# Position bias read from two rows of SBUF instead of from a scratch tensor in memory

### Which function is being tuned?

```python
def swa_attention(q, k, v, rel_bias, sinks):
    ...
    s = jnp.einsum('bnqgrd,bnkgd->bngrqk', qb, kk).astype(jnp.float32) * (SWA_HD ** -0.5)
    qi = jnp.arange(BLOCK)[:, None]
    kj = jnp.arange(2 * BLOCK)[None, :]
    dist = qi + BLOCK - kj
    bias = rel_bias.astype(jnp.float32)[t5_bucket(dist)]
    bias = jnp.transpose(bias, (2, 0, 1)).reshape(G, R, BLOCK, 2 * BLOCK)
    band = (dist >= 0) & (dist < WINDOW)
    ...
    s = jnp.where(valid[None, :, None, None], s + bias, -jnp.inf)
    ...
```

### What was edited?

TensorE makes the rows with the four heads of a group side by side: value n of head r of the group stands at place 4n + r. That takes eight matmuls of 128 columns, each writing every fourth element of PSUM, in place of one of 256 columns. ScalarE copies two rows of 1024 values to SBUF, one for each group, into space that `kvs` and `ckv` use later. ScalarE then issues two transfers from SBUF to SBUF: partition p of a group gets one run of 768 values (3 KB) from place 4p of its group's row. The scratch tensor, its write and SyncE's wait for it are dropped. The bias now has the heads innermost, and VectorE reads it with a step of four elements.

```diff
-        rows_sb, _ = sb("rows_sb", DIST)
...
+        rows_sb, _ = sb("rows_sb", DIST * RS, kvs_at)
...
-        bias = sb("bias", RS * KW)[0].rearrange("p (r n) -> p r n", r=RS)
+        bias, _ = sb("bias", RS * KW)
+        bias_of = bias.rearrange("p (n r) -> p r n", r=RS)
...
-        skew = nc.dram_tensor("skew", [HS, DIST], F32)
...
             sp.wait_ge(mss_ready, 1)
             load(4)
-            sp.wait_ge(rows_out, 16)
-
-            for g in range(GS):
-                sp.dma_start(bias[TOK * g:TOK * g + TOK, :, :],
-                             bass.AP(skew, RS * g * DIST, [[1, TOK], [DIST, RS], [1, KW]])).then_inc(bias_in, 16)
             load(6)
...
-            pe.matmul(bank(6, 0, DIST)[0:HS, :], rel[0:BUCKETS + 1, :], hot[0:BUCKETS + 1, :],
-                      start=True, stop=True).then_inc(rows_ready, 1)
+            for n in range(2):
+                for r in range(RS):
+                    last = pe.matmul(bank(6 - n)[0:GS, r::RS], rel[0:BUCKETS + 1, r::RS], hot[0:BUCKETS + 1, P * n:P * n + P],
+                                     start=True, stop=True)
+            last.then_inc(rows_ready, 1)
...
             act.wait_ge(rows_ready, 1)
-            act.activation(rows_sb[0:HS, :], bank(6, 0, DIST)[0:HS, :], ACT.Copy).then_inc(rows_copied, 1)
-            act.wait_ge(rows_copied, 1)
-            act.dma_start(skew.ap(), rows_sb[0:HS, :]).then_inc(rows_out, 16)
+            for n in range(2):
+                act.activation(rows_sb[0:GS, 512 * n:512 * n + 512], bank(6 - n)[0:GS, :], ACT.Copy).then_inc(rows_copied, 1)
+            act.wait_ge(rows_copied, 2)
+            for g in range(GS):
+                row = rows_sb[g:g + 1, :]
+                act.dma_start(bias[TOK * g:TOK * g + TOK, :],
+                              bass.AP(row.tensor, row.offset, [row.ap[0], [RS, TOK], [1, KW * RS]])).then_inc(bias_in, 16)
...
             dve.wait_ge(bias_in, 32)
-            dve.tensor_tensor(bias[:, :, 0:OWN], bias[:, :, 0:OWN],
+            dve.tensor_tensor(bias_of[:, :, 0:OWN], bias_of[:, :, 0:OWN],
                               mla_mask[:, 0:OWN].unsqueeze(1).broadcast_to([P, RS, OWN]),
                               ALU.add).then_inc(bias_done, 1)
...
-                dve.scalar_tensor_tensor(p_swa[:, 2 * n:2 * n + 2, :].rearrange("p r n -> p (r n)"), bank(n, 0, 2 * KW),
-                                         DS ** -0.5, bias[:, 2 * n:2 * n + 2, :].rearrange("p r n -> p (r n)"),
+                dve.scalar_tensor_tensor(p_swa[:, 2 * n:2 * n + 2, :], bank(n, 0, 2 * KW).rearrange("p (r n) -> p r n", r=2),
+                                         DS ** -0.5, bias_of[:, 2 * n:2 * n + 2, :],
                                          ALU.mult, ALU.add).then_inc(ss_added, 1)
```

More of the change, by code:

```diff
@@ L168, in hybrid_layer @@
         x_own, _ = sb("x_own", HALF)
-        kvs = sb("kvs", 2 * 2 * GS * DS)[0].rearrange("p (t n) -> p t n", t=2)
+        kvs, kvs_at = sb("kvs", 2 * 2 * GS * DS)
+        kvs = kvs.rearrange("p (t n) -> p t n", t=2)
         ckv = sb("ckv", KT * KVL)[0].rearrange("p (t n) -> p t n", t=KT)
+        rows_sb, _ = sb("rows_sb", DIST * RS, kvs_at)
         kr = sb("kr", KT * ROPE)[0].rearrange("p (t f n) -> p t f n", t=KT, f=2)
@@ L267, in hybrid_layer @@
         ones_set = sem("ones_set")
-        rows_ready, rows_copied, rows_out, bias_in, bias_done = (
-            sem("rows_ready"), sem("rows_copied"), sem("rows_out"), sem("bias_in"), sem("bias_done"))
+        rows_ready, rows_copied, bias_in, bias_done = (
+            sem("rows_ready"), sem("rows_copied"), sem("bias_in"), sem("bias_done"))
         mrs_spread, xrs_spread = sem("mrs_spread"), sem("xrs_spread")
@@ L525, in _ @@
             last.then_inc(own_turned, 1)
-            pe.wait_ge(rows_copied, 1)
+            pe.wait_ge(rows_copied, 2)
             pe.wait_ge(mask_step, 1)
```

### What did one profiled run look like?

One profiled execution on the slowest core, in us unless ns is written; L12 is line 12 of the kernel. 1 busy time (PEld: TensorE's weight loads), 2 busy tenths in 40 slices (PEclk: granted clock), 3 DMA queues, 4 the chain that ended last, 5 costly groups with the idle time before them and its releaser, 6 DMA issues.

```text
span 228.4 us, 2587 instructions; the slowest of 8 cores (226.5 to 228.4 us)
## 1 busy us (share of the span) xinstructions
PE 194.3 (85%) x1073; PEld 104.6 (46%) x1073; DVE 67.7 (30%) x131; ACT 55.5 (24%) x111; POOL 5.4 (2%) x12
## 2 busy tenths in 40 slices
PE   7899999999899999999997999986766566639681
PEld 7599988999333645475332333321212121113120
DVE  0278589945311584744202020110001000010001
ACT  2287399701311253324111120010100010001001
POOL 1000000010200000000000000000000000000000
PEclk9999999999999999999999999999999999999999
DMA  6999999999999999999999999999999999999951
GB/s 111 258 382 309 336 339 357 320 282 397 343 339 327 339 350 353 339 347 347 336 341 329 350 310 357 334 351 351 346 349 343 330 350 337 346 334 354 273 196 46
DMA packets 10052, 73.31 MB, mean 321 GB/s; under 512 B 1280, under 2 KB 2217, under 8 KB 3642
## 3 DMA queue, kind: packets, MB, share of 16 engines
q1 hardware_dynamic: 9792, 72.98, 94.8%
q10 hardware_dynamic: 250, 0.18, 0.3%
HBM read 72.88 MB, written 0.27 MB: 320 GB/s over the span
## 4 chain that ended last, share of the span: by engine, by line
PE 49%; DMA 40%; SPq 4%; DVE 3%; issue 1%; ACT 1%; POOLq 0%; DVEq 0%
DMA ring<-w_down 29%; PE ps L421 23%; DMA ring<-w_q 6%; PE ps L441 5%; DMA ring<-w_mk 5%; PE ps L443 5%; PE ps L442 4%; SPq L383 2%; PE ps L747 2%; SPq L338 1%; SPq L340 1%; DVE w_lo L1022 1%; PE ps L733 1%; PE ps L435 1%; PE ps L692 1%
## 5 line engine op out<-in xcount | busy, mean ns | idle before, releaser
L421 PE MATMUL ps<-ring,h2T 128*64 128x512 f32 x128 | 29.9, 599 | 8.4 <-DMA ring<-w_up 8.1
L421 PE MATMUL ps<-ring,uT 128*64 128x512 f32 x96 | 23.2, 603 | 12.3 <-DMA ring<-w_down 11.6
L421 PE MATMUL ps<-ring,own 128*64 128x512 f32 x128 | 29.4, 598 | 0.7 <-DMA ring<-w_q 0.7
L421 PEld LDWEIGHTS ps<-ring,h2T 128*64 128x64 f32 x128 | 8.9, 136 | 26.5 <-issue 22.6
L1274 DVE TENSOR_SCALAR u<-ps,rs 128x512 f32<-128x512 f32 x4 | 3.0, 751 | 58.3 <-PE ps L421 58.3
L996 ACT ACTIVATE uT<-ps 128x512 f32<-128x512 f32 x4 | 2.4, 597 | 70.6 <-PE ps L806 70.6
L421 PEld LDWEIGHTS ps<-ring,uT 128*64 128x64 f32 x96 | 6.3, 136 | 28.0 <-issue 14.6
L421 PEld LDWEIGHTS ps<-ring,own 128*64 128x64 f32 x128 | 8.4, 136 | 15.8 <-issue 15.0
L1022 DVE TENSOR_TENSOR w_lo<-ring,w_hi 128x1024 fp32r<-128x1024 f32 (+1 forms) x12 | 13.4, 1154 | 4.2 <-ACT w_hi L854 4.2
L854 ACT ACTIVATE w_hi<-ring 128x1024 fp32r<-128x1024 f32 (+1 forms) x12 | 11.5, 997 | 8.1 <-PE ps L443 5.3
L421 PE MATMUL ps<-ring,oT 128*64 128x512 f32 x48 | 11.0, 598 | 0.5 <-issue 0.5
(11 more groups left out here) (223 smaller groups left out, 260.0 us busy)
## 6 DMA issues: line engine op xcount, KB each, us to landing
ring<-w_up SPq DMA_DIRECT2D x16, 1024.0 KB, 30.7
ring<-w_down SPq DMA_DIRECT2D x14, 1024.0 KB, 33.5
ring<-w_gate SPq DMA_DIRECT2D x6, 2048.0 KB, 25.5
ring<-w_o SPq DMA_DIRECT2D x3, 2048.0 KB, 32.9
ring<-w_q SPq DMA_DIRECT2D x2, 2048.0 KB, 18.2
ring<-w_out SPq DMA_DIRECT2D x2, 2048.0 KB, 32.1
ring<-w_mv SPq DMA_DIRECT2D x2, 1024.0 KB, 16.3
xT<-xT SPq DMA_DIRECT2D x2, 1024.0 KB, 21.5
```

Of the source, the lines that this page charges most:

```text
L421: ins = pe.matmul(acc[TOK * half:TOK * half + TOK, :], act_of(k), w[:, k, HALF * half:HALF * half + HALF], start=first and k == 0, stop=la ...
```

### How fast was the old version?

| | |
|---|---|
| time, median of 3 runs | 231.31 us |
| the profiled execution's own time | 230.23 us |
| its span on the slowest core | 228.4 us |
| spans of the 8 cores | 226.5 to 228.4 us |
| granted TensorE clock, cores 0 to 3 / 4 to 7 | 0.92 / 1.00 |
| PE, DVE, ACT busy | 85%, 30%, 24% of the span |
| SyncE's DMA queue | 72.98 MB, 94.8% of 16 engines' span |
| ScalarE's DMA queue | 0.18 MB, 0.3% |

### Did it help?

The edit cost 2.6% of the run time.

The changed kernel takes 237.09 us (median of 6 runs, 236.85 to 238.9); the kernel before took 231.55 us beside it. The ratio is 1.0261, with a 95% interval of 1.0235 to 1.0286: slower by 2.6%, 6.0 us by the ratio and 5.5 us by the medians.

A forecast was written before the change was run, and what follows sets the result against it. The transfers were taken to set the end, through a long backlog of weights. To 231.3 us it added 6 us lost to the one-row reads, less 2.0 us for the old reads: 235.3 us, range 229.0 to 241.0 us.

The forecast's parts named there:

- the transfers set the end: Last 80 us: the chain of waits runs almost wholly through w_down transfers, one landing 37 us after issue.
- the queue carries a long backlog: Weights' queue: what is taken from it early should come back at the end, what is added be lost there.
- 6 us for the new reads: From about 21 us: weights keep two thirds of their pace during 18 us of row reads, losing 6 us.
- The size of the hole: From about 21 us: 0.39 MB at 21.6 GB/s take 18 us, weights at two thirds pace, 6 us lost.
- The 2.0 us for the old reads: Bias reads issued at 28.1 us: removing them saves 1.1 us of bytes plus 0.9 us of lower rate.
- The other 0.9 us: Around the old bias landing: 316 GB/s against 346 over 10 us, 0.30 MB not moved, 0.9 us.
- the backlog hides a later TensorE: Near 10 us: seven more matmuls and a longer ScalarE copy delay TensorE some 2 us, at no cost.
- strongest way to the other side: Row reads slip between weights waiting for memory, at no cost: 229.3 us; faster by over 0.2% had chance 0.39.
- an estimate of 14.5 us for the read: Bias read from the rows: partitions 0 to 3 behind one of 16 ports sharing 435 GB/s, 14.5 us.

The follow-up runs named there:

- half the dose: The changed kernel, but group 0 reads its runs from the one row and group 1 from the partitions written to: 232.01 us, ratio 1.0042 to the kernel before.

### Why was the prediction right, and where its sizes were off?

The main cause of the 5.5 us (231.55 to 237.09 us) is that all sixteen DMA engines read the 0.39 MB of bias from two neighbouring partitions of SBUF. ScalarE's queue, which carries these reads, held the engines for 9.4 us; with each read run taken from a partition of its own it held them for 1.8 us. The weights on the same engines wait behind. On core 0 a read run of 3 KB took 1.44 us in the median, against 0.12 us for the shortest, while the weights' own packets kept their 0.31 us. With the same number and size of transfers, on the same queue at the same time, but each run read from a partition of its own, the ratio to the kernel before was 0.999; from memory it was 1.000; from the two rows, but on SyncE's queue, where the old reads stood, it was 1.022; from the two rows with one start for all runs it was 1.024. So it is the source, not the queue, the moment, the matmuls, the layout or the overlap of the runs.

The prediction named this: that the transfers set the end, that many engines reading one row would be slow, that the weights behind would wait, and that this would last to the end, since the queue carries a long backlog. It added 6 us for the new reads to 231.3 us, took 2.0 us off for the old ones, and gave 235.3 us; measured were 237.09. Nothing it had seen priced the new reads: it held slower by a chance of 0.51 against 0.39 for faster, and its range of 229.0 to 241.0 us had room for both. That the sign came out as it said is in part luck.

*The size of the hole* was an estimate: 18 us with the weights at two thirds of their pace, 6 us lost. The trace of after shows a shorter and deeper one: 12 us, from 24 to 36 us, at 133 GB/s on core 0, where the kernel before moved 341. That is (341 - 133) x 12 us = 2.5 MB, 7.2 us at 346 GB/s. From 36 to 44 us the rate was 384 against 339 GB/s, which gave 1.0 us back. The 6.2 us left are near the estimate, though neither the length nor the depth was; that the two products agree is luck.

*The 2.0 us for the old reads* were to be taken off, and the time does not show them; by these sums most of the 1.8 us between forecast and result lies here. With the new transfers made harmless (each run from a partition of its own) the old reads are gone, and the time is that of before, ratio 0.999 (0.996 to 1.002). Of the 2.0 us, 1.1 us were the time of the 0.39 MB themselves. They cannot be saved: the core moves as many bytes as before (73.30 MB against 73.31), only fewer from memory. The other 0.9 us were a dip from 44 to 54 us that was read from one core: 316 GB/s on core 7, but 324 to 336 on the other seven of the same run. What is left shows in the average core more than in the slowest: over the runs behind that ratio the mean span of a core was 227.2 us with the harmless transfers and 227.9 before, that of the slowest core 228.7 and 229.1.

*That the backlog hides a later TensorE*, by some 2 us, was only partly so. The size was near: the first matmul on weights started at 13.6 to 16.3 us on the eight cores before, and at 15.5 to 18.1 us after. But the step left out that SyncE waits for TensorE's early results before it issues the second w_q panel. In the kernel with each run from a partition of its own, the core where the first weights' matmul slipped from 13.66 to 20.34 us (its place before, in another run) issued that panel at 52.7 us, saw its rate fall to 205 GB/s, and ended at 229.5 us, while another core with the panel issued at 48.1 us ended at 225.6 us. The four cores that issued it by 48.6 us ended at 225.6 to 227.1 us (all eight before: 226.5 to 228.4), the four later ones at 228.6 to 229.5. So a saving may be there on some cores, and the slowest core, which is the metric, doesn't have it. How much of the missing 2.0 us this explains was not measured by itself.

The forecast's strongest way to the other side was that the row's reads slip in between the weights at no cost. That happens when the source is spread: 356 GB/s from 24 to 36 us on core 0, where the kernel before had 341. It does not happen from the two rows, which left 133.

The page "SBUF — State Buffer" of the Trainium skill, section "Door 1: The DMA port swizzle", puts partitions 0 to 3 behind one port and partition 64 behind another. The runs agree in direction: the ratio was 1.026 with rows at 0 and 1, and 1.012 with rows at 0 and 64. By the page's 435 GB/s over 16 ports, an estimate of 14.5 us for the read was given; on core 0 its packets were under way for 12.0 us (33 GB/s), so the measured read was quicker than that estimate.

The lower TensorE clock of cores 2 and 3 in the trace after (0.86, mean) is not the cause. Cores 0 and 7 had 0.99 and 0.98, and their spans, 234.4 and 233.5 us, are nearly as long as core 3's 235.0.

What stays open: why half the bytes from the one row cost about a sixth of the loss and not half (ratio 1.004). The engines were held by the bias runs for 3.3 us then, against 8.8 us in the change and 1.3 us with all runs spread, as a mean of the eight cores; so twice the shared runs held them 7.5 us longer than none, where half of them held them 2.0 us longer. That fits runs that wait for all others under way with them, fewer with half the dose, but more than these two doses were not measured. The runs also don't separate a port from some other group of neighbouring partitions.

### What carries over to other kernels?

Here a transfer inside SBUF was cheap only when its source was spread over partitions: 0.39 MB from 64 partitions a group held the engines for 1.3 us, from two neighbouring rows for 8.8 us (mean of eight cores), and everything else that is queued on the engines paid for it. When a queue is meant to stay full, look at GB/s by window, not at the share of time that the DMA is busy: on core 0 it stayed at 0.90 or above through a hole of 69 GB/s. Before a saving in bytes is counted, check on every core that nothing else, here the issue of the next panel, decides when the queue runs low.

### What did the runs show of the hardware that was not expected?

Reading the same 8 KB of memory over and over in 3 KB runs held up little: 316 GB/s stayed on core 0 from 24 to 36 us (303 to 316 on the eight cores), where the SBUF rows left 133.

VectorE pays for the heads being innermost. With a step of four float32 elements the mask's addition on 128x512 took 1.09 us (0.685 us before), and the bias addition 0.83 to 0.84 us (0.55 us before). Here that is off the path: the kernels with the loss removed have it too (1.08 to 1.10 us for the mask's addition).

TensorE's granted clock fell to 0.50, the lower of its two levels, between 10 and 20 us on some cores of the kernel before, of the change and of the two variants without its loss, and a wait for the one-hot table just before does not decide it. In the kernel before, core 4 had waited 0.96 us and the clock fell; core 7 had waited 1.10 us and it stayed at 1.00. With the reads from memory, core 1 had not waited, and it fell. Where it fell, the twenty filler matmuls took 6.05 to 7.42 us instead of 4.73.
